# Hybrid decoder layer on eight cores: new order of the convolution, gate and cast steps in the front, and of the casts in the last join

## What was changed

In the front, TensorE takes both chunks' gates of the step before, and the side work, ahead of the odd chunk's fp32 convolution, which had stood between the two chunks' gates. VectorE takes `lru_first` ahead of the odd chunk's read-back, and ScalarE casts the odd chunk behind the roots. In the last step the two remaining gate products of tile M0 (GT 1, then GT 0, with GT 1 in bank 7 instead of bank 1) stand ahead of the last convolution, and the load of the next tile's input waits for GT 0, now the later of the two. In the last join the cast of each 128-row part is issued one part ahead of the copies.

```diff
--- before.py
+++ after.py
@@ -340,7 +340,7 @@
         return c if T > M0 else c % 2
 
     def bank_gt(T, c):
-        return c if T > M0 else (0, 1, 4, 5)[c]
+        return c if T > M0 else (0, 7, 4, 5)[c]
 
     def xr_ps(T, c):
         return ps[4][:, 64 * c:64 * c + 64] if T == SMP else ps[bank_xr(T, c)][:, :]
@@ -578,11 +578,12 @@
                     if u:
                         lru_gates((u - 1) // 2, 2 * ((u - 1) % 2) + h)
                     side(4 * u + h)
-                    if h == 0:
-                        conv_pe(u // 2, 2 * (u % 2) + 1)
-                    if u + 1 == NU:
-                        pe.wait_ge(*(l_v[M0, 3, "C3"] if h else l_a[M0, 2, "XE"]))
-                        proj_fm(M0, h, 512 + h * 128, gt_ps(M0, h), "GT")
+                    if u + 1 == NU and h == 0:
+                        pe.wait_ge(*a_v[M0, 3, 0, "SCL"])
+                        proj_fm(M0, 1, 640, gt_ps(M0, 1), "GT")
+                        pe.wait_ge(*l_a[M0, 2, "XE"])
+                        proj_fm(M0, 0, 512, gt_ps(M0, 0), "GT")
+                conv_pe(u // 2, 2 * (u % 2) + 1)
                 for h in range(2):
                     if u + 1 < NU:
                         front_xr((u + 1) // 2, 2 * ((u + 1) % 2) + h)
@@ -597,7 +598,7 @@
 
             pe.wait_ge(*xt_lane(M0 + 1)[M0 + 1])
             for c in range(4):
-                pe.wait_ge(*(l_a[M0, c, "GE"] if c < 2 else l_a[M0, 3, "TI"]))
+                pe.wait_ge(*(l_a[M0, 0, "GE"] if c == 0 else l_v[M0, 3, "C3"] if c == 1 else l_a[M0, 3, "TI"]))
                 proj_fm(M0 + 1, c, c * 128, xr_ps(M0 + 1, c), "XR")
             pe.wait_ge(*a_v[M0, 3, 1, "SCL"])
             sum_sq(M0)
@@ -951,15 +952,15 @@
                     if u:
                         gate_acts((u - 1) // 2, 2 * ((u - 1) % 2) + h)
                     side(4 * u + h)
+                xc_cast(T, c0)
                 if u + 1 == NU:
-                    for c in (2, 3, 0, 1):
+                    for c in (2, 3, 1, 0):
                         gate_evac(M0, c)
-                for h in range(2):
-                    xc_cast(T, c0 + h)
                 side(4 * u + 2)
                 for h in range(2):
                     if u:
                         in_sqrt((u - 1) // 2, 2 * ((u - 1) % 2) + h)
+                xc_cast(T, c0 + 1)
                 for h in range(2):
                     if u + 1 < NU:
                         xr_evac((u + 1) // 2, 2 * ((u + 1) % 2) + h)
@@ -1067,9 +1068,13 @@
             if n + 1 == TEND:
                 for s in range(nsub):
                     ln_sqrt(n, s, 1)
-                for s in range(4):
+                h_cast(n, 0)
+                h_cast(n, 1)
+                for s in range(2, 4):
+                    h_copy(n, s - 2)
                     h_cast(n, s)
-                    h_copy(n, s)
+                h_copy(n, 2)
+                h_copy(n, 3)
                 return
             for s in range(3):
                 ln_sqrt(n, s, 1)
@@ -1352,11 +1357,12 @@
         def front():
             for u in range(NU):
                 T, c0 = u // 2, 2 * (u % 2)
-                for h in range(2):
-                    conv(T, c0 + h)
-                    side(4 * u + h)
+                conv(T, c0)
+                side(4 * u)
                 if u:
                     lru_first(u - 1)
+                side(4 * u + 1)
+                conv(T, c0 + 1)
                 side(4 * u + 2)
                 side(4 * u + 3)
                 if u:
@@ -1632,7 +1638,7 @@
                 src = xpreT[:, 512 * T:512 * T + 512]
             else:
                 if T == M0 + 1:
-                    po.wait_ge(*l_p[M0, 1, "GT"])
+                    po.wait_ge(*l_p[M0, 0, "GT"])
                 elif T > M0:
                     po.wait_ge(*f_p[T - 2, 18, "D"])
                 src = xmainT[:, 512 * (T - M0):512 * (T - M0) + 512]
```

## The computation

```python
def decoder_layer(x, positions, conv_hist, lru_h0, k_buf, v_buf, ...):
    z = jnp.einsum('bsd,de->bse', x, w_in) + b_in
    xr, gate, q, k, v = jnp.split(z, SPLITS, axis=-1)
    x_ext = jnp.concatenate([conv_hist.astype(xr.dtype), xr], axis=1)
    xc = causal_conv(x_ext, conv_w, conv_b)                 # width 4, depthwise
    lru_out, lru_last = rg_lru(xc, lru_h0, w_a, b_a, w_x, b_x, lru_lambda)
    #   r, i = sigmoid(xc @ w_a + b_a), sigmoid(xc @ w_x + b_x)   (block diagonal)
    #   a = exp(-8 r softplus(-lambda)); h_t = a_t h_{t-1} + sqrt(1 - a^2) (i xc)
    y_lru = jax.nn.gelu(gate) * lru_out
    ...                                                     # rope, window-128 attention with sinks
    mixed = jnp.concatenate([rms_norm(y_lru, g_lru), rms_norm(y_attn, g_attn)], axis=-1)
    h1 = layer_norm(ALPHA * x + (mixed @ w_out + b_out), ln1_g, ln1_b)
    hid = jax.nn.silu(h1 @ w_gate) * (h1 @ w_up)
    h2 = layer_norm(ALPHA * h1 + hid @ w_down, ln2_g, ln2_b)
    return h2, new_conv, lru_last, new_k, new_v
```

## Where the time went without the edit

| | |
|---|---|
| time, median of 3 runs (us) | 1776.69 (1771.15 to 2026.03) |
| profiled execution, its own time | 1765.45 |
| its span, slowest core | 1763.9 (cores 1744.5 to 1763.9) |
| TensorE matmul busy | 1569.4 (89%) |
| VectorE / ScalarE busy | 1164.0 (66%) / 864.9 (49%) |
| chain that ended last | PE 76%, issue 8%, DVE 8%, ACT 4%, DMA 3% |
| TensorE busy in 30 to 352 us of the span | 224.4 of 322 us |
| TensorE busy in 415 to 1584 us | 1138.2 of 1169 us |

### One profiled run, no edit

The page is one execution under the profiler, slowest core; times in us unless marked ns, Lnnn a source line. Parts: engine busy times, 40 slices in busy tenths (PEclk is TensorE's granted clock), DMA queues, the critical chain, the costliest instruction groups (busy, mean ns, idle before and its releaser), DMA issues.

```text
span 1763.9 us, 27291 instructions; the slowest of 8 cores (1744.5 to 1763.9 us)
## 1 busy us (share of the span) xinstructions
PE 1569.4 (89%) x8282; PEld 722.9 (41%) x8282; DVE 1164.0 (66%) x2196; ACT 864.9 (49%) x1471; POOL 120.0 (7%) x82
## 2 busy tenths in 40 slices
PE   4577776589999999999999999999999999968994
PEld 1233332234444444544454445444543444334531
DVE  2676798665647875786587658856785678563315
ACT  2787887836623662465247415731672276223100
POOL 3200002000110020002000200020002000100000
PEclk9788897789999999999999999999999999988997
DMA  9999991462542364147504740564156326512622
GB/s 153 162 140 124 120 124 58 46 150 89 183 140 61 112 223 140 45 136 244 126 23 141 249 121 25 172 215 108 49 178 203 90 72 211 163 52 96 185 84 78
DMA packets 92981, 224.49 MB, mean 127 GB/s; under 512 B 16708, under 2 KB 36292, under 8 KB 92104
## 3 DMA queue, kind: packets, MB, share of 16 engines
q1 hardware_dynamic: 63272, 180.82, 32.2%
q0 software_dynamic: 29568, 41.93, 18.6%
HBM read 246.88 MB, written 37.10 MB: 161 GB/s over the span
## 4 chain that ended last, share of the span: by engine, by line
PE 76%; issue 8%; DVE 8%; ACT 4%; DMA 3%; another core or an unknown queue 1%; DVEq 0%; ACTq 0%; POOL 0%; POOLq 0%; SPq 0%
PE ps L719 17%; PE ps L696 16%; PE ps L681 16%; PE ps L385 7%; PE ps L737 5%; PE ps L394 3%; PE ps L428 2%; PE ps L620 2%; DVE xh L1143 1%; DVE bnst L1454 1%; PE ps L432 1%; DMA w_in_sb<-w_in 1%; PE ps L631 1%; DMA hidT<-xmainT 1%; PE ps L754 1%
## 5 line engine op out<-in xcount | busy, mean ns | idle before, releaser
L681 PE MATMUL ps<-h1T,wgu 128*128 128x512 bf16 x1408 | 338.9, 380 | 2.9 <-ACT h1T L1025 1.5
L696 PE MATMUL ps<-h1T,wgu 128*128 128x512 bf16 x1408 | 338.0, 380 | 0.4 <-DVE hidT L1485 0.2
L719 PE MATMUL ps<-wdn,hidT 128*128 128x512 bf16 x1408 | 324.7, 379 | 10.7 <-DVE xh L1143 7.7
L1485 DVE TENSOR_TENSOR hidT<-hs_sb,ps 128x512 bf16<-128x512 f32 x176 | 120.6, 685 | 167.9 <-PE ps L696 94.0
L696 PEld LDWEIGHTS ps<-h1T,wgu 128*128 128x128 bf16 x1408 | 137.6, 98 | 165.7 <-issue 4.1
L681 PEld LDWEIGHTS ps<-h1T,wgu 128*128 128x128 bf16 x1408 | 137.3, 98 | 166.1 <-issue 8.7
L719 PEld LDWEIGHTS ps<-wdn,hidT 128*128 128x128 bf16 x1408 | 129.7, 98 | 172.2 <-issue 36.0
L1143 DVE SCALAR_TENSOR_TENSOR xh<-xh,st,vrow_sb 128x1024 f32<-128x1024 f32 (+1 forms) x132 | 168.8, 1283 | 7.2 <-DVE st L1460 0.3
L1032 ACT ACTIVATE hs_sb<-ps 128x512 f32<-128x512 f32 x176 | 102.2, 593 | 110.9 <-PE ps L683 62.5
L983 ACT ACTIVATE pg_sb<-ps 128x512 bf16<-128x512 f32 x128 | 69.5, 595 | 171.4 <-PE ps L620 171.3
L1654 POOL TENSOR_TENSOR xh<-xh,vrow_sb 128x1024 f32<-128x1024 f32 (+1 forms) x33 | 83.4, 2538 | 909.5 <-DMA xh<-xmain 909.3
(11 more groups left out here) (234 smaller groups left out, 2110.4 us busy)
## 6 DMA issues: line engine op xcount, KB each, us to landing
wgu<-wgu_b SPq DMA_DIRECT2D x176, 512.0 KB, 4.1
wdn<-wdn_b SPq DMA_DIRECT2D x176, 256.0 KB, 2.7
xh<-xmain SPq DMA_DIRECT2D x32, 512.0 KB, 6.7
yp<-xh SPq DMA_DIRECT2D x32, 512.0 KB, 6.9
wgu_b<-w_gu POOLq DMA_DIRECT2D x6, 1536.0 KB, 48.7
xh<-xpreT POOLq DMA_DIRECT2D x8, 1024.0 KB, 33.0
hidT<-xmainT POOLq DMA_DIRECT2D x8, 1024.0 KB, 9.5
vrow_sb<-vrow SPq DMA_DIRECT2D x1, 3204.0 KB, 26.1
```

The source lines that it names most:

```text
L681: m = pe.matmul(bG[:, :], wgu[:, sl, 0, k, :], h1T[:, k, :], start=k == 0, stop=k == 7)
L696: m = pe.matmul(bU[:, :], wgu[:, sl, 1, k, :], h1T[:, k, :], start=k == 0, stop=k == 7)
L719: m = pe.matmul(ps[s][:, :], hidT[:, f, s * 128:(s + 1) * 128], wdn[:, i % 4, f2, :], start=f == 0, stop=f == NF - 1)
L1485: ve.tensor_tensor(hidT[:, f, :], sg[:, f % 2, :], ps[(2 * f + 1) % 4][:, :], ALU.mult).then_inc(*f_v.tick(T, f, "HD"))
```

## Forecast, written ahead of the run

The prediction took a loop of waits between ScalarE and TensorE, with no engine full, to bound the front. Gains of 17 us (steps), 7 us (front's end) and 4.5 us (last join), summed as 28 us, gave 1747 us, range 1731 to 1766.

## Measured

New time over old: 1.0114, so slower.

| | before | after |
|---|---|---|
| time, median (us) | 1775.91 | 1793.82 |
| ratio to before, 95% interval | | 1.0114 (1.0095 to 1.0133) |
| profiled execution, its own time | 1765.45 | 1792.91 |
| its span, slowest core | 1763.9 | 1791.4 |
| TensorE / VectorE / ScalarE busy in the span | 1569.4 / 1164.0 / 864.9 | 1574.5 / 1154.4 / 865.9 |

The kernel became 1.14% slower where 1747 us was forecast. TensorE is busy 5.1 us longer, ScalarE as long as before, VectorE 9.6 us less; the rest of what grew is idle time, and it lies in the front: its end comes 28.3 us later in the traces (389.57 - 361.23), and the spans differ by 27.5 us.

A forecast was written before the change was run, and what follows sets the result against it.

The forecast's parts named there:

- What bounds the front: First 365 us: no engine is full; a step runs as a loop in which ScalarE and TensorE wait for each other.
- The wait of 30.1 us for gate products mostly goes: Front, 60 to 330 us: ScalarE's 30.1 us wait, mostly behind the fp32 convolution, mostly goes with gates first; not all comes back.
- A plain step of 13.1 us instead of 14.6, times the steps, 17 us: Front steps after 72 us: 3.2 + 5.4 + 3.6 + 0.9 = 13.1 us, 1.5 us less each, 17 us in all.
- The end of the front and the last join, 7 + 4.5 us: Front's end: shorter waits for next tile's input and sum of squares, 7 us; last join: two 2.30 us cast waits go, 4.5.
- The way to be slower that was named: Front: clock stays low, XR takes 6.1 us, step 16.5; 14 steps lose 26 us against 11.5 won, about 1791 us.

## Review

### Why the prediction was wrong

**The main cause.** The change made the kernel 1.14% slower because in the front TensorE's odd convolution came to stand behind the side work of the step's second half as well as behind both gates. With the convolution moved ahead of that side work and nothing else altered, the kernel went from 1.0114 to 0.9988 of the time before: 1.26%, some 22 us. In the traces the eleven steps with such side work took 196.1 us before, 228.0 in the changed kernel and 204.9 with that one move. Everything behind the convolution in the step hangs on its start: VectorE's read-back, the next input product into the same bank, and the recurrence and attention work queued behind the read-back on VectorE, on which TensorE's next gates waited in turn. In a step with attention input products as side work, the convolution started 11.3 us after the first gates, where it had started 0.44 us after them.

**What bounds the front.** The forecast said that no engine is full there and that a loop of waits sets the step. That was right: busy times hardly moved (TensorE 1569.4 to 1574.5 us, ScalarE 864.9 to 865.9). Of the 28.3 us that the front grew in the traces, TensorE's busy time took 6.0 (233.6 to 239.5 us from 30 us on); the rest is idle time.

**The wait of 30.1 us for gate products mostly goes.** It did, to 11.9 us. That it was worth time was the error: ScalarE then waited 13.1 us instead of 0.7 for the odd chunk's read-back, and 35.8 us instead of 9.2 for attention scores, and VectorE 29.1 us instead of 15.5 for the convolution. TensorE had used ScalarE's time on the first chunk's gates to run the convolution. The wait that the change attacked was the price of that overlap.

**A plain step of 13.1 us instead of 14.6, times the steps, 17 us: the step that failed.** The sum put the convolution 3.2 us into the step, behind the tanh and the second gates, and had no term for the side work that the diff had put ahead of it as well, though steps 6 to 16 carry some there. The 14.6 us is, in the trace of before, the length of a step that holds 2.9 us of side products; the 13.1 us holds none. In that step, with attention input products as side work, the changed kernel had 8.1 us between the start of the second gates and that of the convolution (266.86 to 274.99), and the step was 19.9 us long. The three new orders together cost 1.73%, some 31 us, against 17 us that were to be won: with all three put back and the rest of the change kept, the kernel took 0.9941 of the time before.

Even without the side work in front, the gates-first order won nothing. Convolution ahead of side work, behind both gates, left the kernel at 0.9988, still 0.47% behind the old orders. The step told of above took 16.8 us in it: TensorE idled there for the tanh alone, 2.57 us, and its own products filled the rest, the convolution at a lowered clock (6.00 us) and the 2.9 us of side products among them. Steps 1 to 5, with no side products at that place, did not shorten by the 1.5 us each that were counted on: 87.3 us before (83.5 to 89.9 over six cores), 92.5 in the changed kernel (84.9 to 92.5). Moving VectorE's read-back ahead of its own side work did not bring the 0.47% back (1.0016). The wait for the first chunk's tanh is what is left in the trace; that it is the cause was not shown by a run of its own, and this part stays open.

**The other two engines.** The forecast gave no price to VectorE's read-back behind `lru_first` and to the split casts. With TensorE's convolution back between the gates and the rest as changed, the kernel took 1.0035 of the time before, and with VectorE's order put back as well 0.9950: there the late read-back cost 0.85%, since TensorE's next input products waited 43.2 us for it instead of 2.2. The split casts cost nothing measurable. With the convolution late, putting back VectorE's and ScalarE's orders made the kernel slower, 1.0167 instead of 1.0114, so that there the two new orders helped by 0.53%. Their prices depend on where the convolution stands and cannot be added.

**The end of the front and the last join, 7 + 4.5 us.** These held: with the three orders put back, the rest of the change gave 0.59%, 10.4 us (by the interval 6 to 14), against 11.5 forecast. (The forecast's parts add up to 28.5 us, which taken from 1776.69 us is 1748 us and not 1747.) In the changed kernel the wait for the next tile's input went from 10.14 to 3.93 us, VectorE's for the sum of squares from 7.90 to 1.28 us, and the last join, from the first cast to the last copy's end, from 13.3 us (1580.28 to 1593.61) to 8.6 us (1612.81 to 1621.37).

**The way to be slower that was named.** It gave 1791 us, close to the 1793.82 us measured, but by another mechanism: a low clock in the new series, with XR pairs of 6.1 us. XR pairs mostly took 3.6 us, their mean product 415 ns against 418 before, and the convolution's mean fell from 760 to 730 ns. The granted clock did fall over the steps with side work, from 0.86 to 0.79, but TensorE's busy time grew there by only 5.2 us (148.1 to 153.3) of the 31.9 us that these steps lost. The number agreed by luck, the reason did not. The serial order of TensorE was in that sentence; the side work in it was not.

The Trainium skill, on the page TensorE: Matmul & The Clock Gate, section The mechanism, has it that matrix products start and end strictly in program order. The trace agrees: after the change the convolutions waited only 1.2 us in all for their own input, and yet in steps 6 to 16 each started only as the side work ahead of it ended.

### What to carry to other kernels

When an instruction moves in one engine's program, list everything that it now stands behind, side work of other streams too, and take the wait of each of those into the sum; on TensorE, whose products ran in program order here, it inherits them all. A wait in the profile can be the price of an overlap: ask what the awaited engine did meanwhile, and where that work will go. Idle time of an engine is no measure of what its wait costs: 43.7 and 43.4 us of TensorE's idle time ahead of the gates went with 1.0114 (the changed kernel) and 0.9988 (the convolution ahead of the side work).

### What the runs showed of the hardware that was not expected

In one step the clock fell in the gap that the change opened, and whatever came first behind it paid. This is the step with attention input products as side work. After TensorE had waited for the tanh and for ScalarE's casts, the granted clock was 0.50 from 270.0 to 273.3 us, the lower of its two levels (1.2 GHz of 2.4), and eight side products took 3.59 us; in the kernel before, at 1.00, they took 1.89 us. With the convolution put ahead of the side work, it was the convolution that began at 0.50 (254.5 to 258.0 us; 6.00 us instead of 3.60), and the side products took 1.90 us. Both orders paid some 2.5 us there. Over all the steps with side work that does not hold: TensorE was busy 153.3 us at a mean granted clock of 0.79 in the changed kernel, and 146.7 us at 0.86, for the same 716 products, with the convolution ahead. The order in which TensorE idled more in these steps, 74.8 against 58.2 us, ran more of its work at the lower clock.
